# Value products of 64 columns by 256 queries, the second block's first channel norm moved into the merge, and roots moved behind the key copies

**Profiler page.** One profiled execution on the slowest core, in us unless ns is written; L12 is line 12 of the kernel. 1 busy time (PEld: TensorE's weight loads), 2 busy tenths in 40 slices (PEclk: granted clock), 3 DMA queues, 4 the chain that ended last, 5 costly groups with the idle time before them and its releaser, 6 DMA issues.

```text
span 2340.4 us, 38920 instructions; the slowest of 8 cores (2337.5 to 2340.4 us)
## 1 busy us (share of the span) xinstructions
PE 2299.5 (98%) x12698; PEld 1082.9 (46%) x12698; DVE 1526.8 (65%) x2541; ACT 857.7 (37%) x1785; POOL 512.2 (22%) x558
## 2 busy tenths in 40 slices
PE   6999999999999999999999999999999999999998
PEld 3444444444444444444444444444444444444445
DVE  3676547999557555999945654699975775453224
ACT  3454545222144554411133555431115445432112
POOL 1143332000124334100102433400013333320000
PEclk9999999999999999999999999999999999999999
DMA  7333377343554347543354435843335543564333
GB/s 166 63 60 69 57 173 146 72 79 61 126 104 82 55 84 194 113 84 69 80 127 81 76 68 120 179 90 72 67 69 99 110 84 66 104 136 81 67 63 97
DMA packets 54963, 221.99 MB, mean 95 GB/s; under 512 B 5360, under 2 KB 12144, under 8 KB 44272
## 3 DMA queue, kind: packets, MB, share of 16 engines
q0 software_dynamic: 27072, 163.85, 39.4%
q1 hardware_dynamic: 27408, 55.48, 7.5%
q10 hardware_dynamic: 288, 0.17, 0.0%
HBM read 366.55 MB, written 16.78 MB: 164 GB/s over the span
## 4 chain that ended last, share of the span: by engine, by line
PE 95%; DVE 2%; issue 1%; DMA 1%; ACT 1%; POOL 0%; DVEq 0%; ACTq 0%; SPq 0%; POOLq 0%
PE psum L487 71%; PE psum L735 13%; PE psum L619 2%; PE psum L529 2%; PE psum L651 1%; PE psum L668 1%; DVE arena L1397 1%; PE psum L642 1%; DMA arena<-win 1%; PE psum L549 1%; PE psum L518 1%; PE psum L593 0%; DVE arena L1400 0%; PE psum L611 0%; DMA arena<-x 0%
## 5 line engine op out<-in xcount | busy, mean ns | idle before, releaser
L487 PE MATMUL psum<-arena 128*128 128x512 bf16 (+1 forms) x8104 | 1791.2, 377 | 4.0 <-DVE arena L1400 2.4
L487 PEld LDWEIGHTS psum<-arena 128*128 128x128 bf16 x8104 | 790.6, 98 | 926.5 <-issue 14.4
L1397 DVE SCALAR_TENSOR_TENSOR arena<-arena 128x1024 f32<-128x1024 bf16 (+5 forms) x672 | 639.6, 982 | 73.0 <-ACT arena L977 32.4
L2125 POOL TENSOR_TENSOR arena<-arena 128x512 f32<-128x512 f32 (+3 forms) x324 | 393.9, 1220 | 711.6 <-DVE arena L1397 497.9
L1397 DVE SCALAR_TENSOR_TENSOR arena<-arena,psum 128x512 f32<-128x512 f32 (+1 forms) x288 | 196.8, 685 | 322.4 <-PE psum L487 219.9
L735 PE MATMUL psum<-arena 128*128 128x512 bf16 x1408 | 332.6, 379 | 0.0
L1400 DVE TENSOR_TENSOR arena<-psum,arena 128x512 bf16<-128x512 f32 (+1 forms) x288 | 197.8, 691 | 171.2 <-PE psum L487 117.1
L1149 ACT ACTIVATE arena<-psum 128x512 f32<-128x512 f32 x176 | 104.9, 597 | 460.5 <-PE psum L735 446.2
L735 PEld LDWEIGHTS psum<-arena 128*128 128x128 bf16 x1408 | 137.7, 98 | 166.2
L1400 DVE TENSOR_TENSOR arena<-arena 128x4 f32<-128x4 f32 (+8 forms) x311 | 156.1, 517 | 57.3 <-ACT arena L977 14.1
L1137 ACT ACTIVATE arena<-psum 128x512 f32<-128x512 f32 x192 | 114.5, 596 | 182.4 <-PE psum L487 180.3
(11 more groups left out here) (110 smaller groups left out, 1079.0 us busy)
## 6 DMA issues: line engine op xcount, KB each, us to landing
arena<-wgu POOLq DMA_DIRECT2D x44, 1024.0 KB, 8.7
arena<-win POOLq DMA_DIRECT2D x48, 768.0 KB, 8.8
arena<-win POOLq DMA_DIRECT2D x26, 1024.0 KB, 11.4
arena<-wdn POOLq DMA_DIRECT2D x32, 704.0 KB, 6.1
arena<-wbr POOLq DMA_DIRECT2D x16, 768.0 KB, 8.3
arena<-wout POOLq DMA_DIRECT2D x8, 1024.0 KB, 14.3
xmid<-arena SPq DMA_DIRECT2D x16, 512.0 KB, 7.9
arena<-x SPq DMA_DIRECT2D x24, 256.0 KB, 6.3
```

The lines of the kernel that those rows point to most:

```text
L487: ins = pe.matmul(out, lhsT=w[:, k * width + lo:k * width + lo + 128], rhs=rhs(k), start=k == 0, stop=k == nk - 1)
L1397: return ve.scalar_tensor_tensor(out=out, in0=in0, scalar=scalar, in1=in1, op0=op0, op1=op1)
L2125: return po.tensor_tensor(out=out, in0=in0, in1=in1, op=op)
```

**Timings so far.**

| what | before |
|---|---|
| median of three runs | 2343.14 us |
| profiled execution, its own time | 2341.67 us |
| its span | 2340.4 us |
| TensorE (PE) busy | 2299.5 us, 98% |
| VectorE (DVE) busy | 1526.8 us, 65% |
| ScalarE (ACT) busy | 857.7 us, 37% |
| GpSimd (POOL) busy | 512.2 us, 22% |
| chain that ended last | PE 95%, DVE 2%, issue 1%, DMA 1%, ACT 1% |

**Computes.**

```python
def sliding_window_attention(q, k, v, sinks):      # 8 query heads, 2 key heads, width 64, window 128
    ...
    probs = (p / (jnp.sum(p, axis=-1, keepdims=True) + jnp.exp(sink - m))).astype(v.dtype)
    out = jnp.einsum('bnhgqk,bnkhd->bnqhgd', probs, vb)       # the value products
    return out.reshape(b, s, Q_WIDTH)

def conformer_conv(z, w_dw, b_dw, ln_g, ln_b):
    a, gate = jnp.split(z, 2, axis=-1)
    y = a * jax.nn.sigmoid(gate)
    y = causal_depthwise_conv(y, w_dw) + b_dw          # 31 taps
    y = layernorm(y, ln_g, ln_b)                       # the channel norm
    return jax.nn.silu(y)

for l in range(2):
    proj = rmsnorm(x, norm_mix[l]) @ w_in[l]
    ...                                                # four mixers, each 512 wide
    branch = jnp.einsum('nbsc,ncd->nbsd', ys, w_branch[l])
    merged = jnp.einsum('bsnd,nbsd->bsd', gates, branch)      # the merge
    x = x + merged @ w_out[l]
    gate, up = jnp.split(rmsnorm(x, norm_ffn[l]) @ w_gate_up[l], 2, axis=-1)
    x = x + (jax.nn.silu(gate) * up) @ w_down[l]
return rmsnorm(x, norm_final)
```

**Patch.** The products of a value tile (64 channels) with the weights of the two query groups q were two instructions, one into partitions 0 to 63 and one into 64 to 127; now one instruction takes both groups as 256 queries into partitions 0 to 63, and ScalarE copies the result out in two parts. In pass 0 the mean, the root and the scaling of block 1's channel norm move from the queries to the beginning of the merge, GpSimd does its subtractions, and the first four merge units are reordered. In pass 3 the roots come after the query copies, and the final scalings on VectorE move with them. The convolution's pieces are regrouped, and the first weight load no longer waits for x.

```diff
+    def units(H):
+        order = [(j, b) for j in range(8) for b in range(2)]
+        return [(0, 0), (1, 0), (0, 1), (1, 1)] + order[4:] if H == 0 else order
 ...
         def weighted(H, t):
-            p = bank(take(("att_o", H, t), ("att_y", H, t)), (2, 2, 64))
+            p = bank(take(("att_o", H, t), ("att_y", H, t)), (2, 256))
 ...
                 for i, (v, s) in enumerate(terms):
-                    for q in range(2):
-                        o = p[q * 64:(q + 1) * 64, e, :, :].rearrange("p g t -> p (g t)")
-                        ins = pe.matmul(o, lhsT=v, rhs=pt[:, 2 * s + q, :], start=i == 0, stop=i == len(terms) - 1)
+                    ins = pe.matmul(p[0:64, e, :], lhsT=v, rhs=pt[:, 2 * s:2 * s + 2, :].rearrange("p q t -> p (q t)"),
+                                    start=i == 0, stop=i == len(terms) - 1)
 ...
-            for k in range(8):
-                conv(0, 2 * k, 2)
+            for k in range(0, 8, 2):
+                conv(0, 2 * k, 4)
                 norm1_part(1, k)
+                norm1_part(1, k + 1)
 ...
-            short(0, 0, 1, ((1, 0, 5), (1, 5, 5)))
-            conv(1, 10, 5)
+            short(0, 0, 1, ((1, 0, 4), (1, 4, 4)))
+            conv(1, 8, 4)
             keys(0, 0)
-            conv(1, 15, 4)
+            conv(1, 12, 4)
             values(0, 0)
-            conv(1, 19, 4)
             keys(0, 1)
+            conv(1, 16, 4)
             keys_turn(0, 0)
-            conv(1, 23, 4)
             values(0, 1)
-            conv(1, 27, 4)
             keys_turn(0, 1)
+            table1(0)
+            short(0, 1, 0, ((1, 20, 4), (1, 24, 4)))
+            conv(1, 28, 3)
 ...
-                if H == 0 and i == 1:
-                    channel_norm_mean(0, 1)
-                if H == 0 and i == 2:
-                    channel_norm_square(0, 1)
 ...
-            for j in range(8):
-                for b in range(2):
-                    for ni in range(3):
-                        merge(H, j, b, ni)
-                    attend(H, 2 * j + b + 1)
+            if H == 0:
+                channel_norm(0, 1)
+            for u, (j, b) in enumerate(units(H)):
+                for ni in range(3):
+                    merge(H, j, b, ni)
+                attend(H, u + 1)
 ... ScalarE
         def attended(H, t):
-            ac.copy(out=yAt[:, hh * 2:hh * 2 + 2, n * 128:(n + 1) * 128].rearrange("p g (e t) -> p e g t", e=2),
-                    in_=bank(banks.at(("att_o", H, t)), (2, 2, 64))).then_inc(*done("att_y", H, t))
+            p = bank(banks.at(("att_o", H, t)), (2, 2, 2, 64))
+            for q in range(2):
+                ins = ac.copy(out=yAt[q * 64:q * 64 + 64, hh * 2:hh * 2 + 2, n * 128:(n + 1) * 128].rearrange("p g (e t) -> p e g t", e=2),
+                              in_=p[0:64, :, q, :, :])
+            ins.then_inc(*done("att_y", H, t))
 ...
                 key(H, 0)
-                if H == 3:
-                    ny_root(2, 0)
                 values(H, 0)
                 key(H, 1)
-                if H == 3:
-                    ny_root(2, 1)
                 values(H, 1)
             for i in range(12):
-                if H == 0 and i == 4:
-                    query(0, 4)
-                    channel_out(0, 1)
-                    query(0, 5)
 ...
+                if H == 3 and i < 2:
+                    ny_root(2, i)
 ...
+                if H == 0 and u == 0:
+                    channel_root(0, 1)
 ...
+                if H == 0 and u == 1:
+                    channel_out(0, 1)
 ... GpSimd
         def load_first():
             src = weight_src(0, "cf0")
-            po.wait_ge(*ev("x0", 0))
             po.dma_start(out=W[0][:, 0:2048], in_=src[:, 0:2048]).then_inc(*landed("w0a"))
 ...
+        def channel_sub(c):
+            if c == 0:
+                po.wait_ge(*ev("cl_mean", 0, 1))
+            if c == 3:
+                po.wait_ge(*ev("cl_var", 0, 1))
+            po.wait_ge(*ev("cl_y", 0, 0, c))
+            tt(centred[c], yC[:, c, cols(1)], FA[fa.at(("cl", 0, 1))], ALU.subtract).then_inc(*done("cl_pc", 0, 1, c))
```

More of the change, by code:

```diff
@@ L768, in norm_out @@
         def norm_out(H, i, n):
-            p = bank(take(("ny", H, i), ("ny_ln", H, i)), (n,))
+            p = bank(take(("ny", H, i), ("ny_ln", H, i), H == 2), (n,))
             pe.wait_ge(*ev("yp_a" if H == 2 else "ny_a", H, i))
@@ L829, in mixers @@
                 keys_turn(H, 1)
-            else:
-                table1(0)
-                short(0, 1, 0)
             for i in range(12):
@@ L837, in mixers @@
                     query(H, i)
-                if H == 0 and i == 1:
-                    channel_norm_mean(0, 1)
                 if 0 < i < 8:
                     query_turn(H, i - 1)
-                if H == 0 and i == 2:
-                    channel_norm_square(0, 1)
                 if H == 0 and i == 3:
                     short(0, 1, 1)
+                if H == 3 and i == 3:
+                    banks.release(("ny", 2, 0))
+                    banks.release(("ny", 2, 1))
                 if H and i in (3, 6):
@@ L1088, in channel_mean @@
             ac.wait_ge(*ev("cl_1", H, b))
-            m = fresh(("cl", H, b), ("cl_c", H, b, 3))
+            m = fresh(("cl", H, b), ("cl_pc" if H == 0 and b else "cl_c", H, b, 3))
             ac.activation(out=m, in_=bank(banks.at(("cl_1", H, b))), func=AF.Identity, scale=1.0 / 512).then_inc(*done("cl_mean", H, b))
@@ L1204, in begin @@
             values(0, 1)
+            short_copy(0, 1, 0)
+            short_tap(0, 1, 0)
             for c in range(4):
                 conv_out(c, 1)
[L1207 to L1210, removed]
         def mixers(H):
@@ L1218, in mixers @@
                 key(H, 0)
-                if H == 3:
-                    ny_root(2, 0)
                 values(H, 0)
                 key(H, 1)
-                if H == 3:
-                    ny_root(2, 1)
                 values(H, 1)
             for i in range(12):
-                if H == 0 and i == 4:
-                    query(0, 4)
-                    channel_out(0, 1)
-                    query(0, 5)
                 if 0 <= i + AHEAD[H] < 8:
                     gate_u(H, i + AHEAD[H])
-                if i < 8 and (H or i not in (4, 5)):
+                if i < 8:
                     query(H, i)
-                if H == 0 and i == 1:
-                    channel_mean(0, 1)
+                if H == 0 and i > 7:
+                    channel_square(0, 1, i - 8)
+                if H == 3 and i < 2:
+                    ny_root(2, i)
                 if H == 0 and i == 3:
-                    short_copy(0, 1, 1)
-                    channel_root(0, 1)
-                    short_tap(0, 1, 1)
+                    short(0, 1, 1)
                 if H and i in (3, 6):
@@ L1254, in mixers @@
             short(H, 3, 1)
-            for u in range(16):
-                j, b = divmod(u, 2)
+            if H == 0:
+                channel_mean(0, 1)
+            for u, (j, b) in enumerate(units(H)):
                 if u:
@@ L1722, in channel_sub @@
                 ct = centred[c]
-                if b:
-                    ve.wait_ge(*ev("cl_y", 0, 0, c))
                 if c == 3:
-                    ve.wait_ge(*ev("cl_var", 0, b))
+                    ve.wait_ge(*ev("cl_var", 0, 0))
             tt(ct, yC[:, c, cols(b)], FA[fa.at(("cl", H, b))], ALU.subtract).then_inc(*done("cl_c", H, b, c))
@@ L1738, in channel_mean @@
             tt(sq, mean, mean, ALU.mult).then_inc(*done("cl_m", H, b))
-            for c in range(3):
+            for c in range(3 if H or b == 0 else 0):
                 channel_sub(H, b, c)
@@ L1743, in channel_mean @@
             stt(rs[b], bank(banks.at(("cl_2", H, b))), 1.0 / 512, sq, ALU.mult, ALU.subtract).then_inc(*done("cl_var", H, b))
-            channel_sub(H, b, 3)
+            if H or b == 0:
+                channel_sub(H, b, 3)
         def channel_scale(H, b):
             ve.wait_ge(*ev("cl_rs", H, b))
-            ve.wait_ge(*ev("cl_c", H, b, 3))
+            ve.wait_ge(*ev("cl_pc" if H == 0 and b else "cl_c", H, b, 3))
             for c in range(4):
@@ L1823, in mixers @@
                 key_c(0, 1)
+                offsets(0)
+            key_put(H, 0)
+            if H:
+                key_c(H, 1)
+            if H == 0:
+                short(0, 1, 0)
                 for r in range(2):
                     fill_queries(0, r)
[L1826 to L1835, removed]
             query_a(H, 0)
@@ L1842, in mixers @@
                 query_c(H, i - 1)
-                if H == 0 and i == 1:
-                    channel_mean(0, 1)
                 if H == 0 and i == 3:
[L1846 to L1853, removed]
+                    short(0, 1, 1)
+                if H == 3 and i in (1, 2):
+                    final_pair(i - 1, FIN[0])
+                if H == 3 and i in (4, 5):
+                    final_pair(i - 4, FIN[1])
                 if H and i in (3, 6):
@@ L1862, in mixers @@
```

(21 more changed lines are left out.)

**Predicted.** TensorE was taken as the bound, busy 2299.5 of 2340.4 us, so only its time counted. The terms 13.5 - 3 - 1 + 1 gave about +10 us, taken a little lower for unpriced gains: 2352 us, range 2344 to 2358.

**Outcome.** Change in run time: +0.75%.

The changed kernel takes 2358.24 us (median of nine runs, 2356.32 to 2381.39) against 2343.14 us before: 15.1 us more by the medians. The ratio is 1.0075, 95% interval 1.0052 to 1.0098, so it is slower, by 0.75%. Some executions of every kernel here run longer, at a lower clock on part of the chip; the ratios leave them out, and of the kernel in the last experiment only one execution was free of this.

The account below looks back on a forecast made before the run.

Parts of the forecast that it names:

- value products in one half of the array: Attention units: four 256-query products in one half stream 0.44 us instead of 0.22; about +13.5 us in all.
- The rival that the change of array shape would vanish: Around the value products: without pairs, 0.13 us handovers vanish, 17 us in all, time about 2336 us; faster given 0.10.
- the first load without its wait for x: Kernel start: first weights load beside x; TensorE's 3.7 us wait may move a microsecond either way; not in the sum.
- The opening's gain: First half-sequence: moved norm relieves ScalarE and VectorE, 3 us; convolution pieces in fours save array shape changes, 1 us.
- The merge's beginning: First merge units: the moved norm's table loads cost perhaps 1 us.
- Pass 3: The 2.7 us wait for the key copy goes, but the weights behind it land no sooner: counted as nothing.
- ScalarE's second copy: Attention units: the second copy per unit is hidden in ScalarE's slack, so no cost was counted.

Follow-up runs that it names:

- the last experiment: Changed kernel with its four 256-query value products laid alternately into the two array halves, and four ScalarE copies instead of two: one time of 2344.15 us.

**Why the prediction had the direction and the mechanism right and the size too small.**

The prediction said 2352 us, from 2344 to 2358; the kernel took 2358.24, just above the range. It forecast a loss of 9 us, and 15.1 us were measured: 14 for the value products, 7 for the early first load, less 6 for all the rest.

**The main cause, value products in one half of the array, was right.** The prediction said that two products of 64 columns run side by side in the two halves of TensorE's array, and that products of 256 queries in one half only would add 0.22 us per attention unit, 13.5 us in all. The step from the value products to the transposes grew from 0.35 to 0.56 us. With the paired products and their copy put back alone the kernel took 2344.37 us instead of 2358.24; on top of the restored wait of the first load they were worth 14.2 us. With four products of 256 queries laid alternately into the two halves the step was 0.35 us again and the kernel took 2344.15 us, so the idle half is the cause and not the form of the instruction. The Trainium skill, "TensorEngine Tiling (Array Packing)", section "Tiling Modes", says that different tiles can run matmuls in parallel; these three kernels agree, with 0.35 us for two halves and 0.56 us for one.

**The rival that the change of array shape would vanish was wrong.** It said that without pairs the handovers of 0.13 us around the products disappear and the time is about 2336 us. The profile still shows the products as 128*64 among neighbours of 128*128. A dense product streams 512 columns in 0.219 us, so four products of 256 queries stream for about 4 x 0.109 = 0.44 us, and about 0.12 us of the 0.56 remain as handover, as before the change. The Trainium skill, "TensorEngine Tiling (Array Packing)", section "Tiling Modes", also says that a change of tiling mode drains the engine; the handover agrees with it, though no run here kept the shape and so took it away.

**The term that failed: the first load without its wait for x.** The prediction let it move the opening "by a microsecond either way" and put it at nothing in its sum. It moved the first convolution product from 38.2 to 50.4 us on the mean of the cores, and with the wait alone put back the kernel took 2351.54 us: 6.7 us of the loss, and 7.0 us beside the restored products. The prediction asked only who shares the wires with the first quarter of x. It did not follow what the landed weights release: GpSimd issued three more halves by 14.6 us, and the second quarter of x, asked for when the first had landed, had to travel beside them. Its parts took 16.0 us from issue to landing instead of 6.1, and it was squared from 27.65 us instead of 14.80. That the three halves delay it is read from the order in the trace; holding them back alone was not tried. The Trainium skill, "DMA: Bandwidth & Descriptors", section "Queues, rings and completion order", says that a DMA engine takes turns between the queues that have work; the trace agrees so far that x took those 16.0 us beside three halves of weights on another queue, and 6.1 us mostly beside one.

**The opening's gain was mis-sized in the other direction.** Counted were 3 us from the moved norm and 1 us from longer convolution pieces. With the wait of the first load and the paired products both put back, so that the start is as before, the stretch from the first convolution product to the first gate product took 98.9 us instead of 108.3: 9.4 us. On the mean of the cores 4.0 us of it are the waits on VectorE and ScalarE, which are gone. (Of the 1.8 us of waits on ScalarE that the prediction read, 0.8 stood in pass 3.) The waits named "issue", behind which the profile sees no other engine, shrank by 1.1 us. The granted clock cost 0.9 us instead of 3.0, a term that the prediction did not have. The six products of the moved norm, 1.3 us, only went elsewhere. About 0.9 us are left, near the 1 us counted for longer pieces: 64 small products and two of the first norm's sums take 1.60 us from start to start where they took 1.81, four times. Which of the edits brought about which part was not tried. The late start of the changed kernel made the stretch another 4 us shorter, by 3 us of the waits named "issue" and 0.9 us of the clock, which is why 12 us at the start cost only 7 at the end.

**The merge's beginning cost more than the 1 us allowed.** From the first gate product to the third attention unit it takes 74.8 us instead of 70.2 with both parts put back. Of the 4.6 us 1.3 are the six dense products of the norm that moved there, at 0.22 us each, and 2.5 are waits of PE that were not there before, the longest of 1.7 us; 0.8 us stay open. In the changed kernel it is 76.4 us. The timeline of all engines, of the changed kernel, shows the longest wait:

```profile
204.65 1.28 ACT L962 ACT_TABLE_LOAD   x1
...
205.94 2.93 ACT L1103 ACTIVATE arena<-arena 128x512 bf16<-128x512 f32 x4
...
208.89 1.28 ACT L962 ACT_TABLE_LOAD   x1
210.18 0.42 ACT L1118 ACTIVATE arena<-psum,arena 128x192 bf16<-128x192 f32 x1
...
213.14 0.81 DVE L1685 TENSOR_SCALAR arena<-arena 128x192 bf16<-128x192 bf16 x4
...
214.09 0.80 PE L656 MATMUL psum<-arena 128*128 128x128 bf16 x6 [2.10 <-DVE arena L1685]
```

ScalarE loads a table, applies the norm's last function four times and loads a table back, 5.5 us in a row, before the third unit's softmax at 210.18; the transposes of that unit wait 2.1 us for it.

**Pass 3 was put at nothing and gave 3 to 4 us.** The prediction held that the wait for the key copy goes but the weights behind it land no sooner. The wait for the key copy, 2.7 us on every core before, has gone, and so have waits for a query copy, 2.1 to 3.2 us on five cores. Waits for weights stand in their place, on the mean of the cores 3.1 us instead of 0.8 (2.4 with both parts put back), so most of the 2.7 us was lost again, as the prediction held. The gain is that of the query copies and of the granted clock, which cost 3.0 us before and 1.7 after (1.1 with both put back). The stretch fell from 54.9 to 51.6 us on the mean of the cores, and in the kernel with both parts put back to between 48.3 and 53.1.

**ScalarE's second copy was hidden, as said, but for one place.** ScalarE's busy time rose from 857.7 to 883.9 us, and PE nowhere waits for that line itself. But the wait of the third unit's transposes in pass 0, behind ScalarE's table loads, was 1.7 us on every core with one copy per unit, 2.1 with two and 2.4 with four.

Together: +14 for the products, +7 for the early load, -6 for all the rest by the run with both put back, which is the measured 15. The three stretches add up to -9 us on the mean of the cores; the slowest core, which sets the time, gained less, as the spans of the cores lie further apart (2326.0 to 2334.9 us with both put back, 2337.5 to 2340.4 before). The prediction had +13.5 for the products, 0 for the early load and -3 for the rest, and took about 1.5 off. Without the early load the kernel took 2351.54 us, beside the forecast of 2352; that this is so close is partly luck, as the sizes of the other terms were off in both directions.

**What to carry to other kernels.**

When a product uses only half of the array's columns, lay neighbours into different halves and issue them alternately (no other order was tried); whether they were 128 or 256 wide did not matter here, and the step from one stage's start to the next showed it where the engine's total busy time did not. When a wait in front of a load is removed, follow what the earlier landing releases next on that queue, and what the other queue then has to share with it. By the order in the trace, though it was not tried, a piece of work that needs its own tables belongs where the softmax of the next unit is not behind it on the same engine. And a stretch is best split into waits, clock and work before its gain is credited to one edit.

**What of the hardware had not been expected.**

The clock fell for a short idle time. After PE's 2.1 us wait in the merge the granted clock was 0.51, its level of 1.2 GHz, until about 217.5, and 1.00 on either side. The view by stretches of the changed kernel (stretch, its length, busy time and instructions of PE, PEld, DVE, ACT and POOL, granted clock, DMA share, GB/s):

```profile
203.68:211.58 7.90, 7.85 (x37) 3.35 (x36) 4.59 (x8) 7.82 (x14) 2.54 (x2) 1.00 0.01 2
214.09:217.50 3.41, 3.41 (x16) 1.96 (x17) 3.13 (x5) 0.80 (x1) 2.79 (x3) 0.51 0.13 13
217.50:224.25 6.75, 6.70 (x31) 2.91 (x31) 2.99 (x10) 3.50 (x12) 1.78 (x3) 1.00 0.59 110
```

The transposes, the scores and the dense products behind the wait took 224.25 - 214.09 = 10.16 us, where the next unit's take 233.35 - 224.81 = 8.54: the 2.1 us wait cost 1.6 us more. The fall does not follow every such wait. In the changed kernel the wait stands on all eight cores, of 2.10 to 2.14 us, and the clock fell behind it on five of them; on core 1, with the wait of 2.12 us, the same work took 221.57 - 213.04 = 8.53 us:

```profile
213.04 0.50 PE L656 MATMUL psum<-arena 128*128 128x128 bf16 x6 [2.12 <-DVE arena L1685]
...
221.57 0.62 PE L671 MATMUL psum<-arena 128*64 128x256 bf16 x4
```

The waits named "issue" in the convolution's dense stream of small instructions are waits for instructions, as far as the traces show. In the six kernels profiled, on all cores, every one that is longer than 0.9 us ended 1.2 to 1.6 us after a packet of 16 KB had ended on queue q8, which the page lists as the one for instructions; on the slowest core of the changed kernel the packet ended at 57.24 and PE went on at 58.64. They also depend on when the stream starts: ahead of convolution products they take 2.6 to 5.2 us on any core where it starts at 36.8 to 39.9 us (the two kernels with the wait of the first load put back), and 0.2 to 2.5 us where it starts at 46.2 to 52.7. No run changed how instructions are loaded, so the cause is read from the traces and not tried.
